# Attention by pairs of heads on halves of the TensorE array, with a rearranged front and last pass

**Trace summary.** The page is one execution under the profiler, slowest core; times in us unless marked ns, Lnnn a source line. Parts: engine busy times, 40 slices in busy tenths (PEclk is TensorE's granted clock), DMA queues, the critical chain, the costliest instruction groups (busy, mean ns, idle before and its releaser), DMA issues.

```text
span 1857.9 us, 22631 instructions
## 1 busy us (share of the span) xinstructions
PE 1772.7 (95%) x8387; PEld 1419.8 (76%) x8387; DVE 897.6 (48%) x1265; ACT 476.1 (26%) x871; POOL 164.3 (9%) x208
## 2 busy tenths in 40 slices
PE   6998889999899999999899999999999999999997
PEld 5876768888767777676678877888888888888876
DVE  6676556666634444443564364333434334343336
ACT  3334422222243333433321233111111111111101
POOL 1125551111000101010000000000000000000000
PEclk7899989999999999999999999999999999999998
DMA  7745556565523132250355211121022102102002
GB/s 245 216 117 165 169 163 192 171 193 170 152 76 103 55 87 85 62 160 33 130 170 190 82 58 48 43 69 57 12 68 68 44 24 68 56 11 68 23 0 102
DMA packets 208877, 186.13 MB, mean 100 GB/s; under 512 B 15481, under 2 KB 186618, under 8 KB 208826
## 3 DMA queue, kind: packets, MB, share of 16 engines
q1 hardware_dynamic: 201770, 160.01, 29.4%
q0 software_dynamic: 7056, 25.43, 3.6%
HBM read 140.58 MB, written 44.83 MB: 100 GB/s over the span
## 4 chain that ended last, share of the span: by engine, by line
PE 77%; DVE 4%; issue 2%; DMA 2%; ACT 1%; SPq 0%; DVEq 0%; ACTq 0%; POOLq 0%
PE pm L899 32%; PE ps L899 17%; PE pm L1258 12%; PE aT L1093 3%; PE aS L1116 3%; PE pm L1183 2%; PE aT L1104 1%; PE gps L1038 1%; DVE asc L1832 1%; DVE a_raw L1830 1%; DMA yst<-yb_d 1%; ACT w_hi L1312 1%; PE gps L1043 0%; DVE frow L2099 0%; PE gps L1068 0%
## 5 line engine op out<-in xcount | busy, mean ns | idle before, releaser
L1614 DVE TENSOR_TENSOR w_lo<-w_raw,w_hi 128x1024 fp32r<-128x1024 f32 x105 | 131.3, 1251 | 519.1 <-ACT w_hi L1312 509.5
L899 PE MATMUL ps<-act_hi,w_hi 128*128 128x512 f32 x720 | 253.4, 433 | 1.7 <-DVE est L1716 1.7
L899 PE MATMUL pm<-act_hi,w_hi 128*128 128x512 f32 x768 | 236.8, 389 | 1.1 <-DVE w_lo L1614 1.1
L1312 ACT ACTIVATE w_hi<-w_raw 128x1024 fp32r<-128x1024 f32 x105 | 110.7, 1056 | 494.3 <-PE pm L899 476.4
L899 PE MATMUL pm<-act_lo,w_hi 128*128 128x512 f32 x768 | 236.9, 390 | 0.0
L899 PE MATMUL pm<-act_hi,w_lo 128*128 128x512 f32 x768 | 236.4, 389 | 0.0
L899 PE MATMUL ps<-act_lo,w_hi 128*128 128x512 f32 x720 | 228.9, 400 | 0.0
L899 PE MATMUL ps<-act_hi,w_lo 128*128 128x512 f32 x720 | 226.6, 396 | 0.0
L899 PEld LDWEIGHTS pm<-act_hi,w_hi 128*128 128x128 f32 x768 | 144.1, 188 | 31.4 <-DVE w_lo L1614 1.5
L899 PEld LDWEIGHTS pm<-act_hi,w_lo 128*128 128x128 f32 x768 | 144.1, 188 | 30.5
L899 PEld LDWEIGHTS pm<-act_lo,w_hi 128*128 128x128 f32 x768 | 144.1, 188 | 30.3
(11 more groups left out here) (294 smaller groups left out, 2224.5 us busy)
## 6 DMA issues: line engine op xcount, KB each, us to landing
w_raw<-in_w_in_dram SPq DMA_DIRECT2D x45, 512.0 KB, 5.5
w_raw<-in_w_ffn_in_dram SPq DMA_DIRECT2D x44, 512.0 KB, 4.0
a_raw<-in_w_ada_dram SPq DMA_DIRECT2D x32, 512.0 KB, 4.1
f_raw<-in_w_ffn_out_dram SPq DMA_DIRECT2D x22, 512.0 KB, 4.3
adab<-in_w_ada_dram SPq DMA_DIRECT2D x8, 1024.0 KB, 7.8
pk_d<-pk SPq DMA_DIRECT2D x8, 768.0 KB, 3.8
qkva_d<-est POOLq DMA_DIRECT2D x12, 512.0 KB, 4.5
ast<-qkva_d SPq DMA_DIRECT2D x24, 256.0 KB, 6.4
```

Source lines behind the costliest of these rows:

```text
L899: ins = pe.matmul(dst[:, cols], wt[:, ds % 2, k, :], at[:, cols], start=(first and n == 0), stop=(last and n == 2))
L1312: act.activation(w_hi[:, ds % 2], w_raw[:, ds % NR], ACT.Copy).then_inc(whi_ready, 1)
L1614: dve.tensor_tensor(w_lo[:, ds % 2], w_raw[:, ds % NR], w_hi[:, ds % 2].bitcast(F32), ALU.subtract)\
```

**Timings so far.**

| what | before |
|---|---|
| median of three runs | 1861.08 us |
| the profiled execution: its own time, span | 1859.53 us, 1857.9 us |
| TensorE matmul busy | 1772.7 us (95%) |
| VectorE, ScalarE, GpSimd busy | 897.6, 476.1, 164.3 us |
| chain of work that ended last | 77% TensorE, 4% VectorE, 2% issue, 2% DMA |
| mean DMA rate | 100 GB/s |

**Computes.**

```python
def chunk_band_attention(q, k, v, rel_table):           # 8 heads of 64, chunks of 64, 1024 tokens
    ...                                                  # kb, vb: the keys and values of 9 chunks
    s = einsum('bnqhd,bnkhd->bnhqk', qc, kb) * (dh ** -0.5)
    s = where(valid, s + bias, -1e30)
    p = softmax(s, axis=-1)
    o = einsum('bnhqk,bnkhd->bnqhd', p, vb)

def reference(x, c, ...):                                # D 1024, FFN hidden 2816
    mod = silu(c) @ w_ada + b_ada                        # six shift, scale and gate vectors
    h = rmsnorm(x, norm1_g) * (1 + sc1) + sh1
    qa, ka, va, qkvb, zb, bb, ab, ga, gb = split(h @ w_in)
    ya = chunk_band_attention(qa, ka, va, rel_table)
    yb = gated_deltanet(qkvb, zb, bb, ab, ...)           # 4 heads of 128
    merged = sigmoid(ga) * (ya @ w_branch_a) + sigmoid(gb) * (yb @ w_branch_b)
    x = x + gt1 * (merged @ w_out)
    h = rmsnorm(x, norm2_g) * (1 + sc2) + sh2
    gate, up = split(h @ w_ffn_in)
    x = x + gt2 * ((silu(gate) * up) @ w_ffn_out)
    return rmsnorm(x, final_g)
```

**Modification.** In a turn of stage B both heads are now handled together, 8 pairs in place of 16 tiles. The scores of the two heads go to row halves of the array, in pieces that lie in different banks; the softmax runs on both heads (one instruction where the scalars per partition allow it); the value products alternate between the column halves and land in the two partition halves of one tile. The values of two heads are transposed together. The dense unit of a turn fills first one half of its 1024 columns and then the other, in one double bank `pd`. In the front, the tile `pk` has four buffers in place of two, one reciprocal root is split in two, masked gates and loads come in another order, and delta-rule steps stand at other slots. In the last pass the FFN's last output products are made by token halves; for the first half the sums of squares, the root and the transposes are put between the products of the second half; those four rows are scaled on ScalarE.

```diff
+        S_AT = [0, 3, 7, 11, 14, 18, 22, 26]
+        T_AT = [[3, 7, 11, 14, 18, 22, 26, 29], [4, 8, 12, 15, 19, 23, 27, 30]]
+        PV_AT = [5, 9, 13, 16, 20, 24, 28, 31]
+        def score_pieces(w):
+            if w <= 3 * P:
+                return [(0, 0, w), (1, 0, w)]
+            if w == 4 * P:
+                return [(0, 0, 2 * P), (1, 3 * P, 4 * P), (0, 2 * P, 4 * P), (1, 0, 3 * P)]
+            return [(0, 4 * P, 5 * P), (1, 3 * P, 5 * P), (0, 0, 2 * P), (1, 0, 2 * P), (0, 2 * P, 4 * P),
+                    (1, 2 * P, 3 * P)]
...
-                        ins = pe.matmul(aS[:, 0:min(w, 512)], ast[rows, 0, qt * P:(qt + 1) * P],
-                                        ast[rows, 1, k0:k0 + min(w, 512)], start=True, stop=True)
-                        if w > 512:
-                            ins = pe.matmul(aS[:, 512:w], ast[rows, 0, qt * P:(qt + 1) * P],
-                                            ast[rows, 1, k0 + 512:k0 + w], start=True, stop=True)
+                        for e, c0, c1 in score_pieces(nk_ * P):
+                            rows = slice(e * A_D, (e + 1) * A_D)
+                            if nk_ == BAND and (e, c0) == (1, 0):
+                                pe.wait_ge(fifth_mm, i * 4 + wide_before(j) + 1)
+                            ins = pe.matmul(score_cols(e, c0, c1), ast[rows, 0, j * P:(j + 1) * P],
+                                            ast[rows, 1, k0 + c0:k0 + c1], start=True, stop=True)
...
-                            ins = pe.matmul(aT[0:A_D, 0:P], V[:, e, qt - nk_ + 1 + kt, :],
-                                            PT[:, kt * P:(kt + 1) * P], start=(kt == 0), stop=(kt == nk_ - 1))
+                            for e in range(2):
+                                rows = slice(e * A_D, (e + 1) * A_D)
+                                ins = pe.matmul(tT[rows, 0:P], V[:, j - nk_ + 1 + kt, rows],
+                                                PT[:, e, kt * P:(kt + 1) * P], start=(kt == 0), stop=(kt == nk_ - 1))
...
+                for kk in (k, k + 1):
+                    for n, (wt, at) in enumerate(((w_hi, act_hi), (w_hi, act_lo), (w_lo, act_hi))):
+                        ins = pe.matmul(pd[:, half(h)], wt[:, ds % 2, kk, :], at[:, kk, half(h)],
+                                        start=(kk == 0 and n == 0), stop=(kk == KT - 1 and n == 2))
...
+                ch.link(dve.tensor_reduce(mx[:, :], two[:, :, 0:w], AX_X, ALU.max))
+                dve.tensor_scalar(negm[:, :], mx[:, :], -SCALE, None, ALU.mult).then_inc(negm_ready, 1)
...
-                pk = sbin(stp, "pk", [P, 2, 3, B_H * P])
+                pk = sbin(stp, "pk", [P, 4, 3, B_H * P])
...
+                if d == D_PRE + 4:
+                    norm_rsqrt(0)
...
+                    if first and s == 18:
+                        norm_rsqrt(1)
...
-            ffn_out(10, 0, range(8))
-            token_sums(1)
+            for j in range(16):
+                last_out(j)
+                if j == 10:
+                    last_sums(0)
+                if j in (11, 12, 14, 15):
+                    last_turn({11: 0, 12: 1, 14: 2, 15: 3}[j])
+            for t in (4, 5):
+                last_turn(t, range(KT - 1))
+            last_sums(1)
```

More of the change, by code:

```diff
@@ L240, in hybrid_layer @@
             gst2 = sbin(st2, "gst2", [P, 2, S])
+            sbin(st2, "gap", [P, 2 * P])
             yst = sbin(st2, "yst", [P, 4, S])
@@ L260, in hybrid_layer @@
             gps = psin(pst, "gps", [P, HALF])
+        with ExitStack() as pst1:
+            tT = psin(pst1, "tT", [P, S])
+            pd = psin(pst1, "pd", [P, S])
+            sc = psin(pst1, "sc", [P, 3 * HALF])
         with ExitStack() as pst2:
@@ L287, in hybrid_layer @@
         pre_read = [sem("pre_read0"), sem("pre_read1")]
-        pk_stored = [sem("pk_stored0"), sem("pk_stored1")]
+        pk_stored = [sem(f"pk_stored{n}") for n in range(4)]
         gv_in, xm_ready = sem("gv_in"), sem("xm_ready")
@@ L339, in hybrid_layer @@
         NQ = 13
-        GSLOT = [1, 3, 5, 7, 9, 11, 13, 15, 18, 20, 22, 24, 26]
-        Q_AT = {s: q for q, s in enumerate(GSLOT)}
+        Q_AT_A = {4 + 2 * q: q for q in range(NQ)}
+        Q_AT_B = {2 + 2 * q: q for q in range(NQ)}
         P_D, P_TK, P_GK = range(3)
@@ L477, in _ @@
                         store_pre(t)
-            for e in range(2):
-                sp.wait_ge(pk_stored[e], 80 * (NT // 2))
+            for n in range(4):
+                sp.wait_ge(pk_stored[n], 160)
             sp.dma_start(LB[:, :, :].rearrange("p i j -> p (i j)"), low_d.rearrange("t b i j -> (t b) (i j)"))\
@@ L486, in _, with load_ada_columns @@
             store_conv(9)
+            def load_ada_columns(i, a):
+                sp.wait_ge(asc_ready, i * ADA_PER + a + 1)
+                sp.dma_start(a_raw[:, a % 2], w_ada_v[:, :, bass.ds(i * (ADA_PER * P) + (2 * D + a * P), P)])\
+                    .then_inc(a_in[a % 2], 16)
             load_unit(D_A, 0, w_in_v, C_QA)
+            for a in (0, 1):
+                load_ada_columns(0, a)
+            for t in (4, 5):
+                load_pre(t, 0)
             store_conv(10)
-            for t in range(4, NT):
+            for t in (6, 7):
                 load_pre(t, 0)
@@ L589, in projection_a @@
                     load_unit(D_A + 5, i, w_in_v, i * P + (P + C_KA))
+                if not last:
+                    load_ada_columns(i + 1, 0)
                 next_kd(i)
                 if not last:
-                    for a in (0, 1):
-                        load_ada_columns(i + 1, a)
+                    load_ada_columns(i + 1, 1)
             projection_a(0, first=True)
@@ L598, in _ @@
             projection_a(3, last=True)
[L600 to L604, removed]
             def projection_b(i, last):
+                sp.wait_ge(est_stored[0], 16 * 11)
+                sp.wait_ge(est_stored[1], 16 * 12)
                 load_unit(D_B + 2, i, w_in_v, i * (2 * P) + B_COLS[2])
                 load_unit(D_B + 3, i, w_in_v, i * (2 * P) + B_COLS[3])
-                sp.wait_ge(est_stored[0], 16 * 11)
-                sp.wait_ge(est_stored[1], 16 * 12)
[L613 to L619, removed]
                 if not last:
+                    load_values(i + 1)
                     next_gst(i + 4)
@@ L675, in _ @@
                 load_unit(D_O + b - 4, 0, w_o_v, (b - 4) * P)
+            for k in range(KT):
+                sp.dma_start(gT[:, k:k + 1], final_g[k * P:(k + 1) * P].rearrange("(p a) -> p a", a=1)).then_inc(gT_in, 16)
             sp.wait_ge(dense_mm, D_O)
@@ L815, in _ @@
                 a = 2 * (d - D_PRE)
-                causal(a)
-                causal(a + 1)
+                for t in (a, a + 1):
+                    causal(t)
+                    if t + 2 < NT:
+                        masked_gates(t + 2)
                 scaled(a)
@@ L1073, in gdn_step @@
                 ins.then_inc(gdn_mm, 1)
+            ADA_AT = {4 * a + 7: (a,) for a in range(6)}
+            ADA_AT[31] = (6, 7)
             with pe.Fori(0, 4) as i:
                 for s in range(32):
-                    if s in Q_AT:
-                        gdn_step(i, Q_AT[s])
+                    if s in Q_AT_A:
+                        gdn_step(i, Q_AT_A[s])
                     unit_k(D_A + s // 8, i, s % 8, ps[(D_A + s // 8) % 2])
-                    if s % 4 == 3:
-                        a = s // 4
+                    for a in ADA_AT.get(s, ()):
                         pe.wait_ge(asc_ready, i * ADA_PER + a + 3)
@@ L1085, in attention_slot @@
             def attention_slot(i, s):
[L1086 to L1091, removed]
+                for j in range(NT):
+                    nk_ = min(BAND, j + 1)
+                    k0 = (j - nk_ + 1) * P
+                    if s == S_AT[j]:
+                        pe.wait_ge(ada_all, 1)
+                        pe.wait_ge(exp_ready, i * 16 + 2 * j + LEAD)
+                        if j == 0:
+                            pe.wait_ge(ast_in[0], i * 32 + 32)
+                        for e, c0, c1 in score_pieces(nk_ * P):
[4 more added lines that the diff above has]
+                                            ast[rows, 1, k0 + c0:k0 + c1], start=True, stop=True)
+                            if (e, c0) == (0, 4 * P):
+                                ins.then_inc(fifth_mm, 1)
+                        ins.then_inc(sc_mm, 1)
+                    for e in range(2):
+                        if s == T_AT[e][j]:
+                            pe.wait_ge(pn_ready, i * 16 + 2 * j + e + 1)
+                            pe.wait_ge(at_read, i * 18 + at_index(j=j, e=e) + LEAD)
+                            if e == 0:
+                                pe.wait_ge(pv_read, i * 8 + j + LEAD)
+                            for kt in range(nk_):
+                                ins = pe.transpose(tT[:, kt * P:(kt + 1) * P], Pm[:, e, kt * P:(kt + 1) * P], ident[:, :])
+                                if kt == 0 and (j, e) == (6, 0):
```

(186 more changed lines are left out.)

255 lines of the change are left out of this document (112 added, 143 removed).

**Estimate beforehand.** The prediction took TensorE to bound the kernel where the change acts, with vector and scalar work hidden. Its terms, 19 + 32 + 3 + 4 = 58 us off 1861, gave about 1803 us, range 1772 to 1832.

**Effect.** The kernel now needs 5.2% less time.

The changed kernel takes 1764.4 us (median of four runs, 1761.76 to 1767.39) against 1860.7 us before: a ratio of 0.9484, 95% interval 0.9463 to 0.9505, or 96.3 us less. The forecast was 1803 us with a range from 1772 to 1832.

What follows compares the result with a forecast made beforehand.

Steps and rivals of the forecast that it cites:

- The step that failed: Attention's scores and value products: 70 us off if both array halves work together, counted as 30 to 35 us.
- sequencer gaps: Attention, before score and value groups: 38.6 us of gaps, about half going with 32 groups of each kind, 19 us.
- both terms: Attention: 32 us for array halves working together on scores and values, plus 19 us for fewer gaps before their groups.
- Its outer case: Attention's scores and values: both array halves fully parallel, the kernel near 1765 us.
- The front: Before the attention: extra buffers and moved reciprocal roots counted at 4 us, from 23 us of TensorE idling.
- The last pass: Tail: half of the sums of squares and transposes moves ahead of the last products, counted at 3 us.
- The transposes: Attention: the transposes, like the dense steps, keep their number; no gain was counted for them.
- The way to the slower side: Attention: halves in turn, 32 pairs each stall TensorE about 1.2 us; near 1873 us; chance of slower 0.05.

**Why the time fell further than forecast.**

**Main cause: the two heads do run at the same time on the halves of the array, nearly in full.** After the change the value products of two heads over 640 keys take the 1.31 us that one head's took, and the scores of two heads take 1.46 us where one head alone takes 1.35. With dense work put between the two heads' value products, all else as changed, the kernel takes 38.5 us longer (1802.9 us); with dense work between the two heads' scores, 34.9 us longer (1799.3 us). Added up, that is 73.4 of the 96.3 us gained; no run kept both apart at once. In the trace each of the two makes the attention stage 38.2 us longer, together 76.4 of the 80.0 us that it became shorter. Each of these edits also brings back 32 groups; what that is worth is told below.

The Trainium skill, page "TensorEngine Tiling (Array Packing)", Overview, puts the gain where the contracted dimension or a free dimension of an operand is at most 64 at up to twice. The trace agrees: the busy time of the value products went from 66.1 to 33.3 us, and that of the scores is 36.5 us against 69.6 with the heads kept apart (73.8 before the change).

**The step that failed: "A pair needs more weight loads and smaller pieces with a wait between them, so I count 30 to 35 us."** The prediction named 70 us as what two halves at work together would take off, and then counted less than half of it, 32 us in its sum, for weight loads, pieces and a wait whose price no row showed. The busy time of scores and values fell from 139.9 to 69.8 us, all of the 70. The added weight loads didn't show: 20 loads and products of a pair of value groups fit into the time that 10 had needed. The pieces and the wait cost the scores about 0.1 us a wide pair: 1.46 us for two heads in six pieces, 1.35 for one head in three. In the kernel before, one head over 640 keys had taken 1.34 us in two pieces (786.32 to 787.66 us):

```profile
786.32 1.12 PE L1116 MATMUL aS<-ast 64*128 64x512 f32 x2
787.28 0.38 PE L1119 MATMUL aS<-ast 64*128 64x128 f32 x2
```

**The gaps were counted beside time that held them already.** The prediction took half of 38.6 us of sequencer gaps, 19 us, as a term of its own. Those gaps are idle time of the weight loader. The 15.5 us among them don't even stand before score groups: they are 0.24 us before each of the two loads of the last 128 columns of the 32 wide tiles, inside a group. TensorE's matmul row shows no idle time before the value products, before the change (0.0) and after: the loader's gap lies under the end of the matmuls ahead of it. What keeping the heads' groups apart cost beyond busy time shows their price: the values gained 32.8 us of busy time and cost 38.5, the scores gained 33.1 and cost 34.9, so 64 more groups with their gaps are worth about 7.5 us, little more than the 5.6 us between the fastest and the slowest run of the changed kernel. By both terms the prediction had 51 us for the attention, and 73.4 were measured. Its outer case, both halves in full and near 1765 us, met the time within 1 us, but that is luck, as its sum is wrong: 89 us of attention and 7 elsewhere, where about 73 and the front's 14 were measured.

**The front was mis-sized by a factor of over three.** Put down as 4 us, it is worth 13.7 us: that much comes back when the front alone is put back (1778.1 us). Before the change TensorE waited 7.1 us there for masked gates from GpSimd and 5.9 us for tiles from memory, after it 0.4 us for each. With only the order of gates and loads put back, 9.7 us return. The granted clock goes with them: over the front it was 0.96 before, 1.00 after, and 0.95 again with the order put back. Before the change it fell from 2.4 to 1.2 GHz twice there, at 148.3 and at 230.2 us, each time within the longest wait of its kind (4.0 us for masked gates until 149.2 us, 4.9 us for a tile until 231.3 us). Windows around these two stretches in the kernel before, with clocks of 0.54 and 0.53:

```profile
148.00:155.50 7.50, 6.31 (x12) 3.75 (x13) 6.88 (x4) 0.60 (x1) 3.31 (x4) 0.54 0.81 261
230.00:237.20 7.20, 5.88 (x17) 4.77 (x18) 4.63 (x4) 1.14 (x8) 6.57 (x9) 0.53 1.07 315
```

In the traces the front became 19.2 us shorter: 11.6 us of idle time of TensorE and 7.6 us of its busy time, with nearly as many products (625 and 620). These waits could have been read before the change; the prediction looked at the idle share of the front and not at what ended it.

**The last pass was taken at 3 us and brought 0.4.** What follows the last product of the FFN became 7.6 us shorter (26.1 to 18.5), as the change intends. But the eight blocks of last products, with the sums, the transposes and the waits put between them, became 6.9 us longer: they ran from 1805.8 to 1831.8 us before and from 1708.8 to 1741.7 after. So what moved ahead of the last products was nearly all paid there, where the prediction counted a gain of 3 us. This is read from the two traces; no run tried it alone.

**The transposes did not keep their number, as the prediction had it.** Those of the values of two heads are made together, 32 instructions in place of 64; the attention's transposes were busy for 47.8 us before (33.5 + 8.7 + 5.6) and 40.9 after (36.6 + 4.3). No run tried this alone.

**What was right:** that TensorE's own time sets the end of this stage, that the softmax would stay hidden (TensorE's idle time in the attention stage went from 6.0 us to none), and so that the pairs would not stall. The way to the slower side that it named (halves in turn, pairs that stall) didn't happen in either part.

**What stays open:** stage A is 4 us longer after the change, and as long with the old front (252.1 us). All of it is idle time of TensorE, 17.5 us before and 21.7 after: in the changed kernel it waits there 13.7 us for `At`, `Uf` and `Tm`, results that the delta-rule steps pass on, where the kernel before shows no such waits and 8.7 us more of others. These steps stand at other slots, which may be why; that was not tried. Of the 96.3 us, 73.4 came back with the heads kept apart and 13.7 with the front put back; the other 9 were not isolated. The 6.9 us of the transposes and the 6.0 us of idle time that went from the attention stage are likely parts, with stage A's 4 us against them.

**What to carry to other kernels.**

When operands fill half the rows or half the columns of the array, put two independent products on the two halves and alternate them in the instruction stream; here that halved 140 us of TensorE work, and the order alone was worth 17 us for the value products. When a trace shows a price for full overlap and no row speaks against it, let that case carry weight in the range rather than discount it to the middle. Don't add the weight loader's idle time to matmul busy time (here 38.6 us of such gaps stood for about 7.5 us), and read what ends the waits of a stage before sizing a reordering of it.

**What the runs showed of the hardware that was not expected.**

Two heads' score pieces in head order, not alternating, still take only 1.68 us where alternating takes 1.46 and one head alone 1.35: the second head's first product starts 0.33 us into the group, though it stands behind all of the first head's in the program. By the spacing of the records within each half, the six products of the first head start from 702.62 to 703.59 us and those of the second from 702.95 us on, so products of one half overtake those of the other. For the column halves the same order takes 2.02 us against 1.31 and 2 x 1.31.

The weight loads of the two column halves run side by side too. The loader's timeline for one head's value group before the change, and for a pair's after it:

```profile
789.18 1.06 PEld L1093 LDWEIGHTS aT<-PT,V 128*64 128x64 f32 x10 [0.36 <-issue]
...
705.80 1.07 PEld L1159 LDWEIGHTS tT<-PT,V 128*64 128x64 f32 x20 [0.36 <-issue]
```

The Trainium skill, page "TensorE: Matmul & The Clock Gate", Part 3, says that weight loads overlap running matmuls only where the row group differs. This case's trace differs, and already before the change: the ten loads of one head's group, all on the same 128 rows and the same 64 columns, were busy for 1.06 of the 1.31 us in which its ten products ran. After it the 20 loads of two column halves, again on the same rows, took 1.07 us beside 1.31 us of products.
